# Projections of values and output gate from fp32 matmuls to three fp32r products, with low parts from GpSimd

## The edit

The four slots of values and gate get high and low parts like the others, which makes 14 instead of 10 split slots in a layer's input projection. Their high parts are made by ScalarE, their low parts by GpSimd. TensorE reads them with `product` (three fp32r products) from `xs`. The f32 copy `xT` is no longer filled at the input of a layer, only for the router. On ScalarE, the casts of w_out's four slots move behind the new ones; on VectorE, the third low part of w_out moves from behind the mLSTM's norm to behind the last transposed probabilities. A slot of values or gate is free for its next load when its low part is made. The diff, without the renamed counts and small waits:

```diff
--- before.py
+++ after.py
...
@@ -286,8 +285,9 @@
                 add(chunk, (lo_ok, n_split))
             for c in range(2):
                 c0 = C_MV + c * CH
-                add(by_k(m, 0, c0, c0 + CH, 4), (half_read[l], c + 1))
-                add(by_k(m, CH, c0, c0 + CH, 4), (vo_mm[l], 2 * (c + 1)))
+                for r0 in (0, CH):
+                    n_split += 1
+                    add(by_k(m, r0, c0, c0 + CH, 4), (lo_ok, n_split))
             FIRST_OUT.append(len(stream))
             for i in range(4):
                 n_split += 1
...
@@ -367,7 +364,7 @@
 
                 return self.it * PER_TURN + (self.split0 + i)
 
-        N_IN = 10
+        N_IN, V_IN, O_IN = 14, 10, 12
 
         def in_run(l):
 
...
@@ -485,6 +482,14 @@
                     k = att[:, t, A_K:A_V].rearrange("p (g n) -> p g n", g=AT_KV)
                     pool.tensor_copy(kdup[:, t], k.unsqueeze(2).to_broadcast([P, AT_KV, 2, AT_D])
                                      ).then_inc(dup_ok[l], 1)
+                run = in_run(l)
+                for i in range(V_IN, N_IN):
+                    pool.wait_ge(lo_ok, run.count(i))
+                    pool.wait_ge(hi_ok, run.count(i + 1))
+                    k, n = run.shapes[i]
+                    hi, lo = run.parts(i)
+                    pool.tensor_tensor(lo, run.raw(i)[:, 0:k * n].rearrange("p (k n) -> p k n", k=k), hi.bitcast(F32),
+                                       ALU.subtract).then_inc(lo_ok, 1)
                 pool.wait_ge(in_rows, 48)
                 for t in range(T):
                     pool.wait_ge(o_ev[l], t + 1)
@@ -526,17 +531,17 @@
             def token_halves(l, n, banks, done, halves=(0, 1), tiles=range(T)):
 
 
+                run = in_run(l)
                 for half in halves:
-                    wait_chunk(pe, n + half)
-                    w = chunk_view(n + half)
+                    pe.wait_ge(lo_ok, run.count(n + half + 1))
                     for t in tiles:
-                        for j in range(4):
-                            i = mm(banks[t][:, :], xT[:, 4 * half + j, t * P:(t + 1) * P], w[:, j, :],
-                                   start=half == 0 and j == 0, stop=half == 1 and j == 3)
-                        if half:
+                        i = product(banks[t][:, :], run, n + half,
+                                    lambda kk: [xs[:, m, 4 * half + kk, t * P:(t + 1) * P] for m in range(2)], 4,
+                                    slice(0, CH), half == 0, half == 1)
+                        if t == T - 1:
+                            i.then_inc(w_read, 1)
+                        elif half:
                             i.then_inc(done, 1)
-                    if not half:
-                        i.then_inc(half_read[l], 1)
 
             def product(o, run, i, a, k, cols, first, last):
 
...
@@ -645,7 +649,7 @@
                 i.then_inc(gtr_mm[l], 1)
 
                 pe.wait_ge(idx_ev[l], IDX_H)
-                token_halves(l, c0 + N_IN, bank[0:2], vo_mm[l])
+                token_halves(l, V_IN, bank[0:2], vo_mm[l])
 
                 pe.wait_ge(atr_ev[l], 3)
                 for h in range(ML_H):
@@ -653,7 +657,7 @@
                            cst[0:ML_H, K_SEL + h * P:K_SEL + (h + 1) * P], gate[0:ML_H, 1, :], start=True, stop=True)
                     if h % 2:
                         i.then_inc(mrow_mm[l], 1)
-                token_halves(l, c0 + N_IN + 2, bank[2:4], vo_mm[l], halves=(0,))
+                token_halves(l, O_IN, bank[2:4], vo_mm[l], halves=(0,))
 
                 pe.wait_ge(conv_ok[l], 2)
                 pe.wait_ge(gtr_ev[l], 2)
...
@@ -993,8 +997,6 @@
 
                 if stage < 3:
                     evacuate(xs[:, 0], xs_hi)
-                if stage != 1:
-                    evacuate(xT, xt_ready, XS_IN[stage // 2] if stage < 3 else None)
 
             def exp_ln_tables():
                 act.preload_act_table_set("natural_log_exp_and_others")
...
@@ -1072,7 +1074,9 @@
                 copy(iqT, bank[0][:, :].rearrange("p (f s) -> p f s", f=2)).then_inc(itr_ev[l], 1)
                 act.wait_ge(itr_mm[l], 2)
                 copy(ikT, bank[1][:, 0:SEQ]).then_inc(itr_ev[l], 1)
+                split_hi(run, V_IN)
                 q_or_k(l, 2)
+                split_hi(run, V_IN + 1)
                 for h in range(IDX_H):
                     act.wait_ge(idx_mm[l], h + 1)
                     if h >= 2:
@@ -1090,18 +1094,23 @@
                    ).then_inc(gtr_ev[l], 1)
                 silu_tables()
                 for half in range(2):
-                    split_hi(out_run(l), half)
+                    split_hi(run, O_IN + half)
+                    if half:
+                        split_hi(out_run(l), 0)
                     act.wait_ge(conv_y[l], half + 1)
                     fn(qk[:, half * ML_H:(half + 1) * ML_H, :], qk[:, half * ML_H:(half + 1) * ML_H, :], ACT.Silu
                        ).then_inc(conv_ok[l], 1)
                 exp_ln_tables()
                 for t in range(T):
-                    act.wait_ge(vo_mm[l], t + 1)
+                    if t == 0:
+                        act.wait_ge(vo_mm[l], 1)
+                    else:
+                        act.wait_ge(w_read, run.count(V_IN + 2))
                     copy(v_tok[:, t], bank[t][:, :]).then_inc(v_ev[l], 1)
                 for h in range(ML_H):
                     act.wait_ge(ml_e[l], h + 1)
                     fn(mld[:, h, :], mld[:, h, :], ACT.Exp).then_inc(ml_d[l], 1)
-                split_hi(out_run(l), 2)
+                split_hi(out_run(l), 1)
 
                 def mix_hi(g):
 
@@ -1126,7 +1135,10 @@
                 rsqrt_start(l, 1, var[:, 0:T * ML_H], rs[:, 0:T * ML_H])
                 exponential(2)
                 for t in range(T):
-                    act.wait_ge(vo_mm[l], T + t + 1)
+                    if t == 0:
+                        act.wait_ge(vo_mm[l], 2)
+                    else:
+                        act.wait_ge(w_read, run.count(O_IN + 2))
                     fn(og[:, t, :], bank[2 + t][:, :], ACT.Sigmoid).then_inc(o_ev[l], 1)
                 exp_ln_tables()
                 exponential(3)
@@ -1136,6 +1148,7 @@
                 exponential(6)
                 mix_hi(1)
                 exponential(7)
+                split_hi(out_run(l), 2)
                 mix_hi(2)
                 split_hi(out_run(l), 3)
                 mix_hi(3)
@@ -1417,6 +1430,7 @@
                     stt(mld[:, h, 0:SEQ], causalT[:, 0:SEQ], gT[:, 0, h:h + 1], m, ALU.add, ALU.subtract)
                     stt(mld[:, h, SEQ:SEQ + P], causalT[:, SEQ:SEQ + P], gT[:, 1, h:h + 1], m[:, P:SEQ],
                         ALU.add, ALU.subtract).then_inc(ml_e[l], 1)
+                dve.wait_ge(lo_ok, in_run(l).count(N_IN))
                 split_lo(out_run(l), 0)
                 for h in range(ML_H):
                     dve.wait_ge(mls_mm[l], h + 1)
@@ -1525,7 +1539,6 @@
                 masked(2)
                 transposed(0)
                 s = mlstm_norm_end(l)
-                split_lo(out_run(l), 2)
                 masked(3)
                 transposed(1)
                 mlstm_gated(l, s)
@@ -1542,6 +1555,7 @@
                 transposed(6)
                 weighted(0)
                 transposed(7)
+                split_lo(out_run(l), 2)
                 mix_lo(l, 2)
                 weighted(1)
                 split_lo(out_run(l), 3)
```

More of the change, by code:

```diff
@@ L244, in build_program @@
         mtr_mm, op_mm = layer_sem("mtr_mm"), layer_sem("op_mm")
-        half_read = layer_sem("half_read")
         hi_ok, lo_ok, w_read = sem("hi_ok"), sem("lo_ok"), sem("w_read")
@@ L321, in chunk_view @@
             return slot_view(n % NSLOT, stream[n][1], stream[n][2])
-        def wait_chunk(eng, n):
-            eng.wait_ge(slot_full[n % NSLOT], 16 * (n // NSLOT + 1))
         XS_IN, XS_MIX, XS_DENSE = (0, 12), (4, 16), 8
@@ L466, in _ @@
             pool.dma_start(ident, consts[:, K_ID:K_ID + P]).then_inc(in_ident, 16)
-            pool.wait_ge(xt_ready, 2)
+            pool.wait_ge(xs_hi, 2)
             pool.dma_start(cst[:, P:], consts[:, P:]).then_inc(in_const, 16)
@@ L572, in feature_pairs @@
                 for j in range(first, first + 2):
-                    i = N_IN - 4 + j
+                    i = V_IN - 4 + j
                     pe.wait_ge(lo_ok, run.count(i + 1))
@@ L592, in attention @@
                 pe.wait_ge(proj_ev[l], T)
-                pe.wait_ge(xt_ready, 4 * (l + 1))
                 for m in range(2):
@@ L750, in o_half @@
                 def o_half(t):
-                    token_halves(l, c0 + N_IN + 2, bank[2:4], vo_mm[l], halves=(1,), tiles=(t,))
+                    token_halves(l, O_IN, bank[2:4], vo_mm[l], halves=(1,), tiles=(t,))
                 numerators(0)
@@ L879, in router @@
                 keep_clock(1, 2)
-                pe.wait_ge(xt_ready, 12)
+                pe.wait_ge(xt_ready, 4)
                 pe.wait_ge(in_rows, 48)
@@ L1026, in q_or_k @@
```

(2 more changed lines are left out.)

## The program it belongs to

```python
for l in range(DEPTH):
    proj = x @ w_in[l]                                   # 256x1024 @ 1024x3148
    mq, mk, mv, mo, mi, mf, aq, ak, av, iq, ik, iw = jnp.split(proj, split_at, axis=-1)
    qk = jax.nn.silu(causal_conv(jnp.concatenate([mq, mk], -1), ml_conv_w[l], ml_conv_b[l]))
    mq_c, mk_c = jnp.split(qk, 2, axis=-1)
    hm = mlstm_chunkwise(mq_c, mk_c, mv, mi + ml_i_b[l], mf + ml_f_b[l])   # mv: values, 512 columns
    hm = head_norm(hm, ml_norm_g[l])
    ml_out = jax.nn.sigmoid(mo) * hm                                       # mo: output gate, 512 columns
    at_out = dsa_attention(aq_r, ak_r, av_h, iq_r, ik_r, iw)
    x = layer_norm(ALPHA * x + jnp.concatenate([ml_out, at_out], -1) @ w_out[l], ln1_g[l], ln1_b[l])
    x = layer_norm(ALPHA * x + ffn(x), ln2_g[l], ln2_b[l])
```

## The kernel as it stood

| what | value |
|---|---|
| time, median of 3 (lowest to highest) | 1519.81 us (1518.80 to 1523.88) |
| profiled execution, its own time | 1521.91 us |
| its span in the trace | 1519.8 us |
| granted TensorE clock, mean | 0.991 |
| TensorE busy (matmuls) | 1480.6 us, 97% |
| VectorE busy | 1204.0 us, 79% |
| ScalarE busy | 930.6 us, 61% |
| GpSimd busy | 22.6 us, 1% |

### One profiled run, no edit

One profiled execution on the slowest core, in us unless ns is written; L12 is line 12 of the kernel. 1 busy time (PEld: TensorE's weight loads), 2 busy tenths in 40 slices (PEclk: granted clock), 3 DMA queues, 4 the chain that ended last, 5 costly groups with the idle time before them and its releaser, 6 DMA issues.

```text
span 1519.8 us, 18791 instructions
## 1 busy us (share of the span) xinstructions
PE 1480.6 (97%) x7080; PEld 1224.5 (81%) x7080; DVE 1204.0 (79%) x1188; ACT 930.6 (61%) x777; POOL 22.6 (1%) x28
## 2 busy tenths in 40 slices
PE   7999999999999999999999999999999999999994
PEld 7868888888958888888878888888888888888883
DVE  4875654446785798898898899889899889889886
ACT  6433434425543477777767777777777777777773
POOL 1000000000000000000000000000000000000000
PEclk9989999999999999999999999999999999999998
DMA  9524555535324399999999999999999999999991
GB/s 348 177 76 146 186 174 194 190 123 189 117 91 149 118 343 379 368 352 369 350 331 365 376 357 363 384 326 345 370 367 362 374 342 353 369 367 364 369 364 42
DMA packets 171345, 430.46 MB, mean 283 GB/s; under 512 B 6720, under 2 KB 23104, under 8 KB 154992
## 3 DMA queue, kind: packets, MB, share of 16 engines
q1 hardware_dynamic: 170256, 423.22, 77.2%
q0 software_dynamic: 992, 5.93, 1.1%
HBM read 428.08 MB, written 1.05 MB: 282 GB/s over the span
## 4 chain that ended last, share of the span: by engine, by line
PE 91%; DVE 5%; issue 2%; ACT 1%; DMA 0%; DVEq 0%; ACTq 0%; POOLq 0%
PE bank L547 25%; PE bank L549 25%; PE bank L548 25%; PE bank L534 4%; PE bank L825 2%; PE bank L904 1%; PE bank L581 1%; PE bank L583 1%; PE bank L582 1%; PE bank L917 1%; PE bank L689 1%; PE bank L507 1%; DVE split L1294 1%; DVE work L1684 1%; DVE x_tok L1285 1%
## 5 line engine op out<-in xcount | busy, mean ns | idle before, releaser
L1294 DVE TENSOR_TENSOR split<-ring,split 128x2048 fp32r<-128x2048 f32 (+1 forms) x397 | 900.1, 2274 | 208.4 <-ACT split L1023 207.9
L1023 ACT CAST split<-ring 128x2048 fp32r<-128x2048 f32 (+1 forms) x397 | 753.6, 1900 | 234.3 <-PE bank L549 234.1
L547 PE MATMUL bank<-split,xs 128*128 128x512 f32 (+3 forms) x1248 | 484.7, 388 | 8.9 <-DVE hs L1571 4.1
L549 PE MATMUL bank<-split,xs 128*128 128x512 f32 (+3 forms) x1248 | 477.4, 383 | 0.0
L548 PE MATMUL bank<-split,xs 128*128 128x512 f32 (+3 forms) x1248 | 476.5, 382 | 0.0
L547 PEld LDWEIGHTS bank<-split,xs 128*128 128x128 f32 x1248 | 235.2, 188 | 54.1 <-issue 6.1
L549 PEld LDWEIGHTS bank<-split,xs 128*128 128x128 f32 x1248 | 234.4, 188 | 45.0
L548 PEld LDWEIGHTS bank<-split,xs 128*128 128x128 f32 x1248 | 234.6, 188 | 41.4
L547 PE MATMUL bank<-split,hs 128*128 128x512 f32 x536 | 209.5, 391 | 1.4 <-DVE hs L1571 1.4
L549 PE MATMUL bank<-split,hs 128*128 128x512 f32 x536 | 208.6, 389 | 0.0
L548 PE MATMUL bank<-split,hs 128*128 128x512 f32 x536 | 208.6, 389 | 0.0
(11 more groups left out here) (204 smaller groups left out, 907.0 us busy)
## 6 DMA issues: line engine op xcount, KB each, us to landing
ring<-moe_gate SPq DMA_DIRECT2D x112, 1024.0 KB, 7.2
ring<-moe_up SPq DMA_DIRECT2D x112, 1024.0 KB, 7.0
ring<-moe_down SPq DMA_DIRECT2D x112, 1024.0 KB, 6.7
ring<-w_in SPq DMA_DIRECT2D x16, 1024.0 KB, 8.5
ring<-ffn_gate SPq DMA_DIRECT2D x11, 1024.0 KB, 5.0
ring<-ffn_up SPq DMA_DIRECT2D x11, 1024.0 KB, 5.1
ring<-ffn_down SPq DMA_DIRECT2D x11, 1024.0 KB, 5.2
ring<-w_out SPq DMA_DIRECT2D x8, 1024.0 KB, 4.8
```

Of the source, the lines that this page charges most:

```text
L547: mm(o, ah, hi[:, kk, cols], start=first and kk == 0, stop=False)
L549: r = mm(o, al, hi[:, kk, cols], start=False, stop=last and kk == k - 1)
L1023: copy(run.parts(i)[0], run.raw(i)[:, 0:k * n].rearrange("p (k n) -> p k n", k=k)).then_inc(hi_ok, 1)
L1294: tt(lo, run.raw(i)[:, 0:k * n].rearrange("p (k n) -> p k n", k=k), hi.bitcast(F32), ALU.subtract).then_inc(lo_ok, 1)
```

## Forecast, written ahead of the run

TensorE was taken to bound the kernel where the change acts. About +2.2 us a layer before the gate's second half, -1.6 us there and at most 0.5 us gained from xT netted about +0.3 us: 1521 us, range 1512 to 1533.

## On the chip

Slower: a run takes 1.2% more time than it did.

The changed kernel takes 1537.96 us (median of 4 runs, 1537.36 to 1538.87), the kernel before 1519.86 us on the same chip. The ratio is 1.0115, with a 95% interval of 1.0096 to 1.0133: the change costs 18 us.

What follows compares the result with a forecast made beforehand.

Steps and rivals of the forecast that it cites:

- TensorE's saving: Values and gate projections: each half drops from 7.06 to 5.6 us, saving 1.4 us a half, 11.5 us of TensorE in all.
- That the saving would hardly reach the end: Chunk products behind the gate's first half: TensorE gains only 1.1 us of a layer's first 4.3 us before ScalarE's values copies.
- GpSimd's speed: GpSimd's low parts: from 2.52 us for 128x512, a part of 128x2048 may take up to 10 us.
- Another 1 to 2 us on VectorE's selection: VectorE's selection beside GpSimd: a split takes 2.70 us, not the mean 2.27 us, adding 1 to 2 us.
- The relu's delay by a cast: ScalarE's high part between its last q and k copy and the indexer's first relu delays VectorE's selection about 1.6 us.
- The clock: A clock that falls in a longer wait may add a little to the net of about +0.3 us.
- The danger that was priced: If GpSimd takes 10 us a part, its third holds back the gate's first half some 6 us a layer: 1532 us.

## Review

### Why the prediction was wrong

It said 1521 us and no change, with 1512 to 1533 us as the range; 1537.96 us were measured. The main cause of the 18 us is that VectorE stands still beside GpSimd: three times a layer one of its tensor_scalar instructions, which take 0.3 to 0.4 us each, does not end before GpSimd's subtraction of 128x2048 has ended (4.30, 4.19 and 3.97 us longer in layer 1), and the convolutions and the selection behind it are what TensorE then waits for. With GpSimd's subtractions cut to one column and all else kept, the kernel took 1519.97 us, against 1519.21 us for the kernel before on that chip. With the same three instructions written with two inputs from SBUF it took 1538.91 us, and with the low parts made by VectorE 1530.60 us.

- **TensorE's saving: right.** It was put at 1.4 us for each half of a projection, 11.5 us in all. At full clock a half took 7.06 us before and 5.7 us after. With GpSimd's subtractions cut to one column TensorE was busy 1471.0 instead of 1480.6 us, 9.6 us less in all.
- **That the saving would hardly reach the end: right.** The prediction had the chunk products run into VectorE's and ScalarE's chain after 1.1 us. With GpSimd's subtractions cut to one column TensorE waited 3.4 us in two layers for the copies of values, as foreseen, and 3.0 us more for the relus of the index score, which was not; nothing was gained.
- **GpSimd's speed: inside what was said, from a row that was misread.** The prediction had up to 10 us for a part of 128x2048, as a danger to TensorE, whose gate product would wait for the third part. A part took 4.6 us, and TensorE waited for none. The 10 us were four times the 2.52 us of a GpSimd multiply of 128x512. That multiply began at 454.20 us, while VectorE's split of 2.70 us, from 452.90 us, was still running; one multiply of the same size and line before it took 1.26 us, and four times that is 5.0 us. So about half of the 2.52 us was itself a wait for VectorE. The Trainium skill, GPSIMD Engine Reference, section 4.1 Engine selection, puts GpSimd at about twice VectorE's time for two-input operations. The trace agrees, with 4.65 us against 2.27 us.
- **"Another 1 to 2 us on VectorE's selection": this step failed.** It took the 2.70 us of a VectorE split beside GpSimd, against a mean of 2.27 us, for a rate at which both slow down, and spread it over the selection. It was a wait, as the kernel before shows, where this multiply of GpSimd ran beside the split:

```profile
452.19 1.26 POOL L491 TENSOR_TENSOR work<-work,rows 128x512 f32<-128x512 f32 x1 [50.24 <-ACT work L978]
```

  GpSimd's multiply had begun at 452.19 us and ended at 453.45 us, the split began at 452.90 us, and 2.70 - 2.27 = 0.43 us is about what was left of the multiply (0.55 us). With subtractions of 4.6 us instead of a multiply of 1.26 us the remainders are ten times as long: 4.30, 4.19 and 3.97 us in layer 1, 4.35, 4.24 and 2.87 us in layer 0. One wait of 2.81 us that VectorE had before took up part of it; from the end of its rotation to the end of its second convolution layer 1 took 39.4 instead of 29.8 us, and layer 0 38.4 instead of 29.8 us. So the term was 9.6 and 8.6 us, over the selection and both convolutions, not 1 to 2 us. The Trainium skill, SBUF — State Buffer, section Who interferes with whom, states that VectorE's second SBUF port pair is GpSimd's only one, locked for a whole instruction by whoever issues first, and that a VectorE instruction with two SBUF inputs or in a two-port fast mode contends for it. The traces here agree: tensor_scalar stood still for up to 4.35 us, and with the same work as scalar_tensor_tensor with a second SBUF input VectorE stood still too, for 4.1 us at one instruction that took 0.49 us in the changed kernel. That tensor_scalar contends because of a fast mode is the Trainium skill's reason; no run here tested it apart.
- **The relu's delay by a cast, "about 1.6 us": put in the right place, and without effect after the change.** ScalarE's new cast of 1.90 us, a high part for values, came between its last copy of q and k and the first relu of the index score, but VectorE itself was not free until 0.5 us after the relu began, because of its first stand. With GpSimd's subtractions cut to one column this relu began in layer 0 2.28 us after that copy had begun, against 0.85 us before: 1.4 us more, near the 1.6 us foreseen, and TensorE waited 1.5 us a layer for the relus.
- **The clock: named, and without a price.** The prediction let a lower clock add a little. After TensorE's stand of 5.67 us before values in layer 1 its clock was 0.53 of full speed, near 1.2 GHz, between 424 and 430 us, which held up nothing, since TensorE waited 2.85 us for the copies of values afterwards. Behind that wait the chunk products took 4.4 instead of 2.6 us. In layer 0 the low clock had hurt the kernel before more (0.57 against 0.72 between 95 and 107 us), and some of the loss came back.
- **The danger that was priced, GpSimd too slow for TensorE at 1532 us, was the wrong one.** It looked at who waits for GpSimd's results. The loss came through VectorE, which in the trace waited for none of them.

What stays open: what the clock is worth over the whole kernel, since no run held it fixed; what the last 2 us of the span are; and what the w_out low part that moved to a later place costs or gives by itself.

### What to carry to other kernels

GpSimd is not a free hand beside a busy VectorE. Before work is given to it, list the VectorE instructions that will start during each GpSimd instruction: each with two inputs from SBUF, and each tensor_scalar like the ones here, can stand still for what is left of GpSimd's instruction (up to 4.35 of 4.6 us here), so a long one is the worst. Here VectorE lost 12.5 us in layer 1 to be spared 9.2 us of work, and doing the work itself was 7.4 us faster over the kernel. Neither was as fast as the kernel before.

A row that is longer beside another engine is first to be read as a wait for that engine's instruction to end: compare the two ends before you call it a slower rate.

An engine that is 97% busy does not make its savings the end's savings. TensorE gave up 9.6 us of work, and even with GpSimd's subtractions cut to one column it then waited for two chains of other engines, 1.5 and 1.7 us a layer.

### What was not expected of the hardware

The stand is in no wait of the profile: it is booked as busy time of the VectorE instruction (one mask of 128x384 at 4.33 us instead of 0.36 us), so the only sign on the page is 23.7 us more busy time for the same 1188 instructions. MAX8 and MATCH_REPLACE8 ran beside GpSimd unhindered, at 0.61 us for two and 0.41 us. And it works both ways, even for tiny work: with the low parts made by VectorE, two GpSimd copies of 128x256 took 2.93 us instead of 0.80 us when they came just behind a VectorE subtraction. The kernel before had a stand of this kind on show, two GpSimd copies that started 0.03 us behind a VectorE split (2.29 us from 392.18 us) and ended 0.6 us after it:

```profile
392.21 2.85 POOL L481 COPY work<-work 128x128 f32<-128x128 f32 x2 [31.61 <-DVE work L1330]
```
